# Three places in VectorE's queue reordered in a kernel of two transformer blocks

### Which function is being tuned?

```python
def long_conv(z, k_f):
    L = z.shape[1]
    zf = jnp.fft.rfft(z.astype(F32), n=2 * L, axis=1)
    y = jnp.fft.irfft(zf * k_f[None], n=2 * L, axis=1)[:, :L]
    return y.astype(z.dtype)

def hyena_mixer(proj, p, k_f):
    u = short_conv(proj, p["hy_conv_w"], p["hy_conv_b"])
    v, x1, x2 = jnp.split(u, HY_ORDER + 1, axis=-1)
    z = v
    for n, gate in enumerate((x1, x2)):
        z = gate * (long_conv(z, k_f[:, n]) + p["hy_skip"][n] * z)
    return rmsnorm(z, p["hy_norm"])
...
def mlstm_scan(q, k, v, ig, log_fg):
...
        scores = jnp.einsum('bhtd,bhsd->bhts', qc, kc) * d_mat
        num = (jnp.einsum('bhts,bhse->bhte', scores, vc)
               + w_inter[..., None] * jnp.einsum('bhtd,bhde->bhte', qc, c_st))
        den = jnp.sum(scores, axis=-1) + w_inter * jnp.einsum('bhtd,bhd->bht', qc, n_st)
        h_out = num / jnp.maximum(jnp.abs(den), jnp.exp(-m_t))[..., None]
...
    mlstm_out = head_rmsnorm(from_heads(h_m).astype(xn.dtype), mlstm_g, MLSTM_HEADS) * jax.nn.sigmoid(m_o)
...
def cross_attention(xn, memn, w_q, w_kv, w_o):
...
    scores = jnp.einsum('bqhd,bkhd->bhqk', q, k).astype(jnp.float32) * (XATTN_HEAD_DIM ** -0.5)
    p = jax.nn.softmax(scores, axis=-1).astype(v.dtype)
    o = jnp.einsum('bhqk,bkhd->bqhd', p, v).reshape(b, s, D_MODEL)
    return o @ w_o
```

### What was edited?

In the long convolution the subtraction of the last group of frequencies moves up by one product (in both orders), and the normalisation of the last head moves from the second group to behind the last group. In the mLSTM `lstm_out(0)` and `head_scaled(1)` change places. In the cross-attention the low halves of head 2 move from ahead of the last maximum to behind the scaling of block 14, so the last maximum moves up; and the two halves of the second slab of output weights are split behind the loop instead of after the blocks 13 and 15 (`XO_SPLITS = {7: (0, 0), 10: (0, 1), 13: (1, 0), 15: (1, 1)}`, 16 blocks). No operation is added or dropped.

```diff
                     V.tensor_tensor(ta, zi[:], Kim[o][:, m, :], ALU.mult).then_inc(sem("spec"), 1)
+                    if m == HC - 1:
+                        dve.wait_ge(sem("spec"), 2 * (HC * o + m + 1))
+                        V.tensor_tensor(Y[:, m, :], Y[:, m, :], ta, ALU.subtract).then_inc(sem("y_last"), 1)
                     free(V.tensor_tensor(tb, zi[:], Kre[o][:, m, :], ALU.mult), im)
-                    if (o, m) == (0, 1):
-                        head_norm(HEADS - 1)
                     if (o, m) == (1, 0):
                         mod_column(11)
                     if m == HC - 1:
-                        dve.wait_ge(sem("spec"), 2 * (HC * o + m + 1))
-                        V.tensor_tensor(Y[:, m, :], Y[:, m, :], ta, ALU.subtract).then_inc(sem("y_last"), 1)
                         evicted(dve, re)
                         evicted(dve, im)
                         V.tensor_tensor(Y[:, 4 + m, :], Y[:, 4 + m, :], tb, ALU.add).then_inc(sem("y_last"), 1)
                 if o == 0:
+                    head_norm(HEADS - 1)
                     for h in range(HEADS):
                         head_split(h)
...
             head_scores(3, 0, "f")
+            lstm_out(0)
             head_scaled(1)
-            lstm_out(0)
             head_scores(3, 1, "b")
...
             for n in range(XH * NT):
 
-                if n >= NT and n % NT == 2:
+                late = n == XH * NT - 2
+                if n >= NT and n % NT == 2 and not late:
                     heads_low(n // NT - 1)
                 if n + 1 < XH * NT:
                     memory_max(n + 1)
...
                 V.tensor_scalar(pbuf[n % 2][:, 0:MEM], pbuf[n % 2][:, 0:MEM], st[:, 3:4], None, ALU.mult).then_inc(sem("p_ready"), 1)
-                if n in XO_SPLITS:
+                if late:
+                    heads_low(n // NT - 1)
+                if n in XO_SPLITS and n < XH * NT - 3:
                     slab_, half = XO_SPLITS[n]
                     split_w("xo", slab_, (half,))
+            split_w("xo", 1)
             heads_low(XH - 1)
```

### What does the profiler show before the change?

One profiled execution on the slowest core, in us unless ns is written; L12 is line 12 of the kernel. 1 busy time (PEld: TensorE's weight loads), 2 busy tenths in 40 slices (PEclk: granted clock), 3 DMA queues, 4 the chain that ended last, 5 costly groups with the idle time before them and its releaser, 6 DMA issues.

```text
span 1652.6 us, 19110 instructions
## 1 busy us (share of the span) xinstructions
PE 1618.8 (98%) x7316; PEld 1273.2 (77%) x7316; DVE 979.0 (59%) x1421; ACT 684.8 (41%) x1068; POOL 154.4 (9%) x157
## 2 busy tenths in 40 slices
PE   7999999999999999999999999999999999999998
PEld 2588765687788888888888787688877788888887
DVE  6986687784544424435789498675444554435353
ACT  5521465323533213325654667965433322212131
POOL 0221000252000000004000000342001100000002
PEclk9999999999999999999999999999999999999999
DMA  9544124422332232223141121544211322222221
GB/s 311 175 153 135 58 63 153 153 72 85 101 102 90 77 113 83 97 96 127 58 177 53 50 77 33 166 152 154 84 53 37 122 73 90 102 102 102 102 102 51
DMA packets 113485, 172.90 MB, mean 105 GB/s; under 512 B 3836, under 2 KB 58684, under 8 KB 113021
## 3 DMA queue, kind: packets, MB, share of 16 engines
q1 hardware_dynamic: 109102, 157.01, 28.1%
q0 software_dynamic: 4304, 14.81, 2.8%
HBM read 167.49 MB, written 4.33 MB: 104 GB/s over the span
## 4 chain that ended last, share of the span: by engine, by line
PE 89%; DVE 7%; ACT 2%; issue 1%; DMA 1%; SPq 0%; DVEq 0%; ACTq 0%
PE bank L911 18%; PE bank L913 18%; PE bank L912 18%; PE bank L948 6%; PE bank L949 6%; PE bank L953 5%; PE bank L1230 2%; PE bank L1150 1%; PE bank L1162 1%; PE bank L1360 1%; PE bank L1080 1%; PE bank L1450 1%; PE bank L1425 1%; PE bank L1608 1%; PE bank L1468 1%
## 5 line engine op out<-in xcount | busy, mean ns | idle before, releaser
L3423 POOL TENSOR_TENSOR arena<-arena 128x512 f32<-128x512 f32 (+1 forms) x55 | 75.1, 1374 | 952.1 <-ACT arena L1743 948.6
L913 PE MATMUL bank<-hx_hi,weight_slots_lo 128*128 128x512 f32 x320 | 124.8, 390 | 0.0
L3359 DVE TENSOR_TENSOR weight_slots_lo<-weight_slots,weights_hi 128x2048 fp32r<-128x2048 f32 x30 | 67.4, 2288 | 94.6 <-ACT weights_hi L2445 94.6
L2445 ACT ACTIVATE weights_hi<-weight_slots 128x2048 fp32r<-128x2048 f32 x30 | 55.8, 1908 | 160.6 <-DMA weight_slots<-in_w_up 114.9
L1712 ACT ACTIVATE weights_hi<-weight_slots 128x2048 fp32r<-128x2048 f32 (+2 forms) x46 | 77.4, 1724 | 92.7 <-DMA weight_slots<-in_ffn_w_down 58.8
L912 PE MATMUL bank<-xn_lo,weights_hi 128*128 128x512 f32 x288 | 112.0, 389 | 0.0
L911 PE MATMUL bank<-sq_hi,weights_hi 128*128 128x512 f32 (+1 forms) x272 | 102.6, 377 | 0.0
L912 PE MATMUL bank<-sq_lo,weights_hi 128*128 128x512 f32 (+1 forms) x272 | 102.4, 377 | 0.0
L913 PE MATMUL bank<-sq_hi,weight_slots_lo 128*128 128x512 f32 (+1 forms) x272 | 102.4, 377 | 0.0
L1698 ACT ACTIVATE arena<-bank 128x512 f32<-128x512 f32 (+2 forms) x99 | 49.0, 531 | 94.0 <-PE bank L913 45.6
L2511 DVE TENSOR_TENSOR weight_slots_lo<-weight_slots,weights_hi 128x2048 fp32r<-128x2048 f32 (+2 forms) x34 | 65.8, 1973 | 29.1 <-ACT weights_hi L1712 29.1
(11 more groups left out here) (488 smaller groups left out, 4093.9 us busy)
## 6 DMA issues: line engine op xcount, KB each, us to landing
weight_slots<-in_w_in SPq DMA_DIRECT2D x24, 1024.0 KB, 7.4
weight_slots<-in_ffn_w_up SPq DMA_DIRECT2D x22, 1024.0 KB, 7.2
weight_slots<-in_w_up SPq DMA_DIRECT2D x16, 1024.0 KB, 6.8
weight_slots<-in_w_down SPq DMA_DIRECT2D x16, 1024.0 KB, 6.8
weight_slots<-in_w_mod SPq DMA_DIRECT2D x14, 1024.0 KB, 9.2
arena<-in_w_mod POOLq DMA_DIRECT2D x32, 256.0 KB, 3.2
weight_slots<-in_w_out SPq DMA_DIRECT2D x8, 1024.0 KB, 8.2
weight_slots<-in_w_xkv SPq DMA_DIRECT2D x8, 1024.0 KB, 7.6
```

The lines of the kernel that those rows point to most:

```text
L913: return mm(ps, ll, rh, start=False, stop=stop)
L2445: A(W_hi[:, s % 2, a:b], W[:, s % 2, a:b], ACT.Copy).then_inc(w_hi, 1)
L3359: V.tensor_tensor(W_lo[:, s % 2, a:b], W[:, s % 2, a:b], W_hi[:, s % 2, a:b].bitcast(F32), ALU.subtract).then_inc(w_lo, 1)
L3423: G.tensor_tensor(acc, acc, sq[i % 2][:, 0:width], ALU.add).then_inc(sq_added, 1)
```

### How long did it take before?

| | |
|---|---|
| median of three runs | 1654.85 us (1653.75 to 1655.2) |
| profiled execution: its own time / its span | 1654.57 us / 1652.6 us |
| TensorE busy (share of the span) | 1618.8 us (98%) |
| VectorE busy | 979.0 us (59%) |
| ScalarE busy | 684.8 us (41%) |
| GpSimd busy | 154.4 us (9%) |
| chain that ended last | TensorE 89%, VectorE 7%, ScalarE 2%, issue 1%, DMA 1% |

### What was predicted before the run?

The prediction took TensorE, 89% of the chain of waits, as the bound. Gains of 0.7 + 0.5 + 0.6 + 0.6 = 2.4 us gave 1652.4 us, range 1650.4 to 1654.4 us.

### What happened to the run time?

The edit hardly moved the run time (+0.19%).

The changed kernel takes 1658.43 us (median of 12 runs) against 1654.76 us before: a ratio of 1.0019, 95% interval 1.0012 to 1.0027. One of the 12 runs took 9342.55 us and counts as slow; the ratio and its interval leave it out, and the other 11 have a median of 1658.22 us. The change made the kernel slower by about 3.7 us (3.5 us by the 11 runs). The profiled execution took 1658.22 us; its span is 1656.3 us, against 1652.6 us before.

The account below looks back on a forecast made before the run.

Parts of the forecast that it names:

- the second order as a gain of 0.5 us: Long convolution, second order: the subtraction passes one 0.6 us product, less its own wait, gaining 0.5 of 0.69 us.
- strongest way to slower: Two moved VectorE operations meet GpSimd's work, stretching about 2 us each; low halves hold a bank: about 1658.5 us; slower: 0.05.
- The first order: Long convolution: TensorE's 1.37 us wait nearly closes, but VectorE becomes the limit, so 0.7 us is gained.
- the forecast half: Long convolution, first order: the moved normalisation takes half its 1.42 us, because GpSimd is then done.
- The mLSTM: TensorE's wait for the bank that the gating frees shrinks by the scaling's place in the queue: 0.6 of 1.04 us.
- The cross-attention: At its end the first wait closes, but the next products wait for the last output sum: 0.6 of 1.64 us gained.

### Why was the prediction wrong?

**The outcome and its cause.** The change was forecast to gain 2.4 us (1652.4 us, 1650.4 to 1654.4), and it lost 3.7 us. The loss itself is about 0.2%, the limit at which the chances were divided (the ratio is 1.0019); direction and range were missed. The main cause is one meeting of two instructions. In the second order of the long convolution, VectorE's last add (128 x 512, two operands in SBUF) began 0.13 us after GpSimd's subtraction of the output weights' halves (128 x 2048) instead of 0.18 us ahead of it, and stood until that was over: 4.93 us instead of 0.69 us. TensorE waited 3.64 us and came back at a granted clock of 0.50. Between the two traces that is 3.80 us of delay and 3.03 us of half clock, 6.83 us together, of which gains elsewhere give back about 3.2 us. With the changed kernel's VectorE order kept and only GpSimd held until the add was done, the time was 1652.6 us; with the second order's subtraction alone put back, 1652.96 us; with that subtraction alone moved up in the kernel before, 1661.02 us.

**The step that failed: the second order as a gain of 0.5 us.** The prediction followed the subtraction that moves up, and priced it rightly: TensorE's wait for it fell from 0.69 to 0.21 us. It did not follow the add behind the subtraction, and put the meeting with GpSimd at nothing in its sum. Two waits that had been covered came into the open. The moved subtraction reads what the instruction directly ahead of it writes, and starts 0.72 us after it where a queue without a wait shows 0.60 us. The add needs the product that now stands directly ahead, and starts 0.79 us after it instead of 0.60 us. So the add starts 2.12 us after the last group's third product instead of 1.81 us, while GpSimd's start, which hangs on TensorE and ScalarE, stays at 1.99 us behind that same product in both traces. The margin of 0.18 us was in the trace of before: add at 353.91, GpSimd at 354.09.

**What the prediction gave 0.05.** Its strongest way to slower was that two moved operations fall on GpSimd's work and stretch by about 2 us each while low halves hold a bank longer, for about 1658.5 us. The kind of mechanism was right: a VectorE operation stretched beside GpSimd. The rest was not. The operation that stretched was not a moved one but the add behind it; it was one stretch of 4.24 us (4.93 less 0.69), and what came on top was the half clock behind the wait (3.03 us), not a bank held by low halves. That 1658.5 us lies next to the measured 1658.43 us is luck. The prediction compared no start of a VectorE operation with GpSimd's, and the chance came out too low.

The Trainium skill, SBUF — State Buffer, "SBUF: two separate sides" and "Who interferes with whom", says that a VectorE instruction with two SBUF inputs contends with a GpSimd instruction that reads SBUF, and that whichever starts first gets the shared ports for its whole instruction while the other fully blocks. The runs agree: with GpSimd's instruction cut from 4.52 to 2.36 us the add took 2.77 instead of 4.93 us; with the add ahead by 0.18 us it took 0.69 us, and GpSimd's instruction 4.89 instead of 4.52 us.

**The first order: 0.38 us of the forecast 0.7.** The wait for the subtraction fell from 1.37 to 0.22 us (a step of 1.15 us), but VectorE became the limit, as forecast, and 0.77 us came back at a new wait for its last fold (the sum and difference of a tile's two halves). The normalisation, moved out of GpSimd's way, took 0.75 us instead of 1.42 us, about the forecast half. The same two uncovered waits, 0.3 us, stand ahead of it on VectorE, which then does not idle until that fold; worked out from the trace, and not run by itself, they are the missing 0.3 us.

**The mLSTM: 0.60 us of 0.6.** TensorE's wait for the bank fell from 1.04 to 0.44 us.

**The cross-attention: 0.58 us of 0.6.** The first wait gave 1.11 us, and the wait for the last output sum behind it took 0.53 us back, as forecast.

**The sum.** Without the meeting the parts come to 0.38 + 0.47 + 0.60 + 0.58 = 2.0 us between the traces. The kernel with GpSimd held back gained 2.2 us (1654.84 less 1652.6; ratio 0.9984, 0.9974 to 0.9994) against the forecast 2.4. What failed was a term left out of the sum, not those in it, but for the first order's, which came out at half.

**What stays open.** Of the changed kernel 11 of 12 runs lie between 1656.09 and 1659.26 us, those with GpSimd held back between 1651.51 and 1653.08 us. That the lower ones of the 11 had the stall with less or none of the half clock would fit (1652.6 plus the 3.8 us of delay is 1656.4 us), but only one of the 11 has a trace, and the kernel before, without the stall, spreads nearly as far (1653.44 to 1656.37 us in 27 runs). So this is not shown.

### What carries over to other kernels?

When an instruction moves in an engine's queue, follow also the ones that lose their cover behind it, and compare their new starts with those of GpSimd's instructions: here 0.31 us of shift across a margin of 0.18 us cost 6.8 us between the two traces, and 5.8 us between the medians with and without the meeting. Where VectorE and GpSimd both work from SBUF near a critical step, let a semaphore decide who goes first, or cut GpSimd's instruction: here one wait added gave 1652.6 us instead of 1658.43 us, and halves gave 1653.46 us. Look for an instruction whose time in a trace is several times that of its twin: here 4.93 us against 0.69 us for the same 128 x 512 add was waiting, though it was shown as busy, and the 2.74 us of a product in the trace of before was the sign to see.

### What was not expected of the hardware?

A wait of TensorE of 3.64 us cost nearly that much again: the next stretch ran at a granted clock of 0.50 (1.2 GHz) and lost 3.03 us, and the same was seen with the one move alone in the kernel before (0.50 in the five microseconds behind an equal wait, 2.85 us lost by the starts in the traces). Before the waits the clock had been 1.00. After a wait of 1.48 us, with GpSimd's instructions halved, the clock stayed at 1.00.

The Trainium skill, TensorE: Matmul & The Clock Gate, Part 1, has the same two levels, 1.2 GHz after idleness and 2.4 GHz in sustained work; the rows show both.
